# Recurrence log sums in row tiles of 32 positions, and an address directive moved ahead of the experts

### What is the reference?

```python
q, f_logit, i, g = jnp.split(x @ w_in, ...)
f = lower_bound + (1.0 - lower_bound) * jax.nn.sigmoid(f_logit)
log_f, k = jnp.log(f), 1.0 - f
# S_t = diag(f_t) S_{t-1} + k_t i_t^T ;  o_t = S_t^T q_t, in chunks:
b = jnp.cumsum(gb, axis=-2)
decay = jnp.exp(where(causal, b[t] - b[s], -inf))
scores = einsum('bhtk,bhsk,bhtsk->bhts', qb, kb, decay)
o = einsum('bhts,bhsv->bhtv', scores, ib) + einsum('bhtk,bhkv->bhtv', qb * jnp.exp(b), state)
```

### What was edited?

The tables for the levels 32, 16, 8 and now 4 are cut into blocks of 32 positions, the one for level 64 into blocks of 64. For each chunk there are four products of 32 rows and 128 columns, each from its own 32 positions into its own PSUM bank, and two of 64 rows and 64 columns; two of 128 rows and 128 columns remain. One exponential of 4 x 128 columns and one of 4 x 256 follow, once all four banks are filled, into new buffers. Level 4 goes through these sums, so the gate products g45, g3 and g23 and what used them are gone; the products with k and q are five and one per head, where they were four and one. In front of `experts` stands an address directive (slot 68 of 256, with the padding jumped over), and the one behind `experts` (slot 128) is gone.

```diff
-SUMMED = 4
+SUMMED = 5
+TWO, ONE = 0, 1
+RT, RB = 4, 32
+INNER = (SUMMED - 1) * TC * RB
...
+    tiles = [np.concatenate([a[b:b + n, b:b + n] for b in range(0, P, n)])
+             for a, n in zip(spans[1:SUMMED] + spans[:1], [RB] * (SUMMED - 1) + [P // 2])]
...
 # GpSimd, for each head
-                        nc.gpsimd.tensor_tensor(four[:, :, :, 0:2], two[:, :, :, 0:2], by, ALU.mult)
-                        nc.gpsimd.tensor_tensor(four[:, :, :, 2:4], eights(k)[:, :, :, 2:4],
-                                                g3[:, h].rearrange("p (c b) r -> p c b r", c=TC), ALU.mult)
-                        pool.wait_ge(*drained(("E", l, h, 2)))
-                        for i, m in enumerate(LEVELS[:SUMMED]):
...
+                        pool.wait_ge(*drained(("E", l, h, RT - 1)))
+                        for i in range(SUMMED):
+                            e = side(h, i, 0)
+                            nc.gpsimd.tensor_tensor(e, e, side_of(kT, h, i, 0), ALU.mult)
...
 # TensorE, for each head
+                        for i in range(RT):
+                            free(("E", l, h, i))
                         for c in range(TC):
-                            key = ("E", l, h, c)
-                            free(key)
-                            nc.tensor.matmul(bank(key), lfh[c], spans[:, 0:HB], start=True, stop=True).then_inc(bank_filled, 1)
-                        key = ("E", l, h, 2)
-                        free(key)
-                        nc.tensor.matmul(bank(key, P), lfh[0], spans[:, HB:HB + P], start=True, stop=True)
-                        nc.tensor.matmul(bank(key, P, P), lfh[1], tri, start=True, stop=True).then_inc(bank_filled, 1)
+                            for i in range(RT):
+                                at = slice(i * RB, (i + 1) * RB)
+                                to = bank(("E", l, h, i), INNER).rearrange("p (v c x) -> p v c x", v=SUMMED - 1, c=TC)[:, :, c, :]
+                                nc.tensor.matmul(to, lfh[c][at], inner[at], start=True, stop=True)
+                        half = P // 2
+                        for c in range(TC):
+                            for i in range(2):
+                                at = slice(i * half, (i + 1) * half)
+                                last = nc.tensor.matmul(bank(("E", l, h, i), half, INNER + c * half), lfh[c][at], outer[at],
+                                                        start=True, stop=True)
+                                if c:
+                                    last.then_inc(bank_filled, 1)
+                        nc.tensor.matmul(bank(("E", l, h, 2), P, INNER), lfh[0], to_edge, start=True, stop=True).then_inc(bank_filled, 1)
+                        nc.tensor.matmul(bank(("E", l, h, 3), P, INNER), lfh[1], tri, start=True, stop=True).then_inc(bank_filled, 1)
...
 # TensorE, for each layer
+                pe.addr_align(256, offset=BRANCH_SLOT, max_nops=0)
                 experts(l)
-
-                pe.addr_align(256, offset=128, max_nops=0)
                 runs = more_path(pe, l, runs, experts_more)
...
 # ScalarE, for each head
-                        for c in range(TC):
-                            key = ("E", l, h, c)
-                            drain(key, qk[:, h % 2, c, 0:4, :], bank(key).rearrange("p (i t) -> p i t", i=4), ACT.Exp)
-                        key = ("E", l, h, 2)
-                        drain(key, qk[:, h % 2, :, CROSS, :], bank(key, T).rearrange("p (c t) -> p c t", c=TC), ACT.Exp)
+                        act.wait_ge(*filled(("E", l, h, RT - 1)))
+                        nc.scalar.activation(edges[:, h % 2], psum[:, 0:RT, INNER:INNER + P], ACT.Exp)
+                        nc.scalar.activation(levels[:, h % 2].rearrange("p v (c i x) -> p i (v c) x", c=TC, i=RT),
+                                             psum[:, 0:RT, 0:INNER].rearrange("p i (g x) -> p i g x", x=RB),
+                                             ACT.Exp).then_inc(drained_by["A"], RT)
...
 # VectorE, before the heads
-                v.tensor_copy(g45[:, :, :, 0], gate[:, :, :, 4])
-                v.tensor_tensor(g45[:, :, :, 1], gate[:, :, :, 4], gate[:, :, :, 5], ALU.mult).then_inc(products_made, 1)
...
 # VectorE, for each head
-                        v.tensor_tensor(eights(four)[:, :, :, 4:6], eights(q)[:, :, :, 4:6], by, ALU.mult)
-                        v.tensor_tensor(eights(four)[:, :, :, 6:8], eights(two)[:, :, :, 6:8],
-                                        by[:, :, :, 1:2].to_broadcast([P, TC, P // 8, 2]), ALU.mult)
-                        dve.wait_ge(*drained(("E", l, h, 2)))
...
+                        dve.wait_ge(*drained(("E", l, h, RT - 1)))
+                        for i in range(SUMMED):
+                            e = side(h, i, 1)
+                            v.tensor_tensor(e, e, side_of(qT, h, i, 1), ALU.mult)
```

More of the change, by code:

```diff
@@ L39 @@
 NW = T // W
+BRANCH_SLOT = 68
 GU = 4
@@ L96 @@
 DIRECT = 3
-SUMMED = 4
-CROSS, FOUR, TWO, ONE, NL = SUMMED, SUMMED + 1, SUMMED + 2, SUMMED + 3, SUMMED + 4
+SUMMED = 5
+TWO, ONE = 0, 1
 NM = len(LEVELS) - DIRECT
+RT, RB = 4, 32
+INNER = (SUMMED - 1) * TC * RB
+SPAN_AT = (0, (SUMMED - 1) * RB, (SUMMED - 1) * RB + P // 2, (SUMMED - 1) * RB + P // 2 + P)
 def constants():
@@ L128, in constants @@
         n += a.shape[1]
-    tables = np.concatenate(spans[:SUMMED] + [i > j] + [sum(masks[:DIRECT + 1])] + masks[DIRECT + 1:], 1).astype(np.float32)
+    tiles = [np.concatenate([a[b:b + n, b:b + n] for b in range(0, P, n)])
+             for a, n in zip(spans[1:SUMMED] + spans[:1], [RB] * (SUMMED - 1) + [P // 2])]
+    tables = np.concatenate(tiles + [i > j] + [sum(masks[:DIRECT + 1])] + masks[DIRECT + 1:], 1).astype(np.float32)
     return np.concatenate([np.asarray(a, np.float32) for a in parts.values()], 1), at, tables
@@ L246, in plan @@
             for h in range(HH):
-                for b in range(3):
+                for b in range(RT):
                     f.add(("E", l, h, b), b, "A")
                 if h:
-                    f.add(("X", l, h - 1), 3, "A")
+                    f.add(("X", l, h - 1), 7, "A")
                     for c in range(TC):
@@ L351, in build @@
         hgrn_sums = region(extra, 7168, [4, KD // 2, P])
-        g45 = region(extra, 9216, [HH, T // 8, 2])
-        g3 = region(extra, 9728, [HH, T // 8, 2])
-        g23 = region(extra, 10240, [HH, T // 8])
         hgrn_parts = region(extra, 0, [2, KD // 2, HB])
@@ L369, in build @@
         tables = region(work, TABLES_AT, [TABLES.shape[1]])
-        spans = tables[:, 0:(SUMMED + 1) * P]
-        masks = tables[:, (SUMMED + 1) * P:]
-        qk = region(extra, 0, [2, TC, NL, P])
+        inner, outer, to_edge = (tables[:, a:b] for a, b in zip(SPAN_AT, SPAN_AT[1:]))
+        masks = tables[:, SPAN_AT[-1]:]
+        levels = region(extra, 0, [2, SUMMED - 1, T])
+        edges = region(extra, 2048, [2, RT, P])
+        qk = region(extra, 3072, [2, TC, 2, P])
         scT = region(extra, 4096, [2, 3, P])
@@ L454, in build @@
         odd_ready, level_picked = sem("odd_ready"), sem("level_picked")
-        products_made, two_ready = sem("products_made"), sem("two_ready")
         pad_set, y_conv = sem("pad_set"), sem("y_conv")
@@ L499, in moe_used, with side, side_of @@
             return unit_used, NQ * QU * l + v + 1
+        def side(h, i, s):
+            if i == 0:
+                return edges[:, h % 2, s, :].rearrange("p (b m) -> p b m", m=LEVELS[i])
+            return levels[:, h % 2, i - 1, :].rearrange("p (b s m) -> p b s m", s=2, m=LEVELS[i])[:, :, s, :]
+        def side_of(t, h, i, s):
+            return t[:, h, :].rearrange("p (b s m) -> p b s m", s=2, m=LEVELS[i])[:, :, s, :]
         def mix_used(l, m):
@@ L720, in _ @@
                         nc.gpsimd.tensor_tensor(e[:, :, :, 0], fours(k)[:, :, :, 0], fours(f)[:, :, :, 1], ALU.mult)
[L721 to L727, removed]
-                        nc.gpsimd.tensor_tensor(four[:, :, :, 0:2], two[:, :, :, 0:2], by, ALU.mult)
-                        nc.gpsimd.tensor_tensor(four[:, :, :, 2:4], eights(k)[:, :, :, 2:4],
-                                                g3[:, h].rearrange("p (c b) r -> p c b r", c=TC), ALU.mult)
-                        pool.wait_ge(*drained(("E", l, h, 2)))
-                        for i, m in enumerate(LEVELS[:SUMMED]):
[L733 to L736, removed]
+                        nc.gpsimd.tensor_copy(e[:, :, :, 1], fours(k)[:, :, :, 1])
+                        pool.wait_ge(*drained(("E", l, h, RT - 1)))
+                        for i in range(SUMMED):
+                            e = side(h, i, 0)
+                            nc.gpsimd.tensor_tensor(e, e, side_of(kT, h, i, 0), ALU.mult)
+                        e = edges[:, h % 2, 2, :]
                         nc.gpsimd.tensor_tensor(e, e, kT[:, h, 0:P], ALU.mult).then_inc(kd_ready, 1)
@@ L985, in hgrn @@
                         free(key)
-                        nc.tensor.matmul(bank(key, P), qk[:, g % 2, 0, CROSS, :], qk[:, g % 2, 1, CROSS, :],
```

(29 more changed lines are left out.)

### Where does the old version spend its time?

One profiled execution on the slowest core, in us unless ns is written; L12 is line 12 of the kernel. 1 busy time (PEld: TensorE's weight loads), 2 busy tenths in 40 slices (PEclk: granted clock), 3 DMA queues, 4 the chain that ended last, 5 costly groups with the idle time before them and its releaser, 6 DMA issues.

```text
span 1452.3 us, 18533 instructions
## 1 busy us (share of the span) xinstructions
PE 1309.4 (90%) x7726; PEld 737.7 (51%) x7726; DVE 365.1 (25%) x941; ACT 303.9 (21%) x755; POOL 97.9 (7%) x178
## 2 busy tenths in 40 slices
PE   8999988879999999888799999888779999988875
PEld 7855633423564765343338856334228765533431
DVE  1442311103616824111020223111021451311103
ACT  0241312112222313222120003121110241222210
POOL 2221000000002510000000000000010130000000
PEclk9999999999999999999999999999999999999998
DMA  9756699999745039999998838999997355899995
GB/s 323 276 228 273 254 430 426 428 427 415 317 140 207 1 153 420 428 428 426 428 420 365 343 137 307 429 427 428 427 414 285 140 231 232 310 429 426 427 427 239
DMA packets 36776, 481.94 MB, mean 332 GB/s; under 512 B 4417, under 2 KB 4737, under 8 KB 6865
## 3 DMA queue, kind: packets, MB, share of 16 engines
q1 hardware_dynamic: 35424, 478.12, 79.8%
q0 software_dynamic: 1120, 2.09, 0.7%
q10 hardware_dynamic: 144, 0.46, 0.1%
HBM read 479.54 MB, written 1.05 MB: 331 GB/s over the span
## 4 chain that ended last, share of the span: by engine, by line
PE 76%; DMA 14%; DVE 4%; ACT 3%; issue 2%; POOL 1%; another core or an unknown queue 0%; SPq 0%; DVEq 0%; POOLq 0%
PE psum L801 15%; PE psum L1100 12%; DMA ring<-in_units 10%; PE psum L832 8%; PE psum L860 8%; PE psum L1060 7%; PE psum L1132 6%; PE psum L1140 6%; DMA memory<-in_units 3%; ACT memory L1266 2%; PE psum L760 2%; PE psum L840 1%; DVE memory L1978 1%; PE psum L1221 1%; ACT memory L1468 1%
## 5 line engine op out<-in xcount | busy, mean ns | idle before, releaser
L801 PE MATMUL psum<-memory,ring 128*128 128x256 f32 x1024 | 224.1, 381 | 1.9 <-DMA ring<-in_units 1.4
L801 PEld LDWEIGHTS psum<-memory,ring 128*128 128x128 f32 x1024 | 195.3, 191 | 29.8 <-DMA ring<-in_units 1.8
L1060 PE MATMUL psum<-memory,x 128*128 128x128 f32 x1024 | 131.6, 282 | 35.0 <-ACT memory L1266 35.0
L1140 PE MATMUL psum<-memory 128*128 128x512 f32 x240 | 119.0, 618 | 42.9 <-DVE memory L1978 22.8
L1060 PEld LDWEIGHTS psum<-memory,x 128*128 128x128 f32 x1024 | 120.4, 193 | 73.5 <-issue 70.6
L1100 PE MATMUL psum<-ring,memory 128*32 128x512 f32 x1152 | 135.1, 608 | 14.2 <-DMA ring<-in_units 14.0
L1266 ACT ACTIVATE memory<-psum,affine_t 128x128 f32<-128x128 f32 x312 | 117.3, 457 | 146.0 <-PE psum L1060 130.5
L1973 DVE TENSOR_TENSOR memory<-memory,psum 128x256 f32<-128x256 f32 x32 | 13.5, 421 | 461.0 <-ACT memory L1456 461.0
L860 PE MATMUL psum<-ring,memory 128*128 128x512 f32 x256 | 112.4, 594 | 1.4 <-DVE memory L1549 0.9
L1100 PE MATMUL psum<-memory 128*32 128x512 f32 x896 | 104.3, 606 | 5.2 <-DMA memory<-in_units 5.1
L1140 PEld LDWEIGHTS psum<-memory 128*128 128x128 f32 x240 | 40.6, 189 | 124.5 <-DVE memory L1978 49.1
(11 more groups left out here) (235 smaller groups left out, 1146.4 us busy)
## 6 DMA issues: line engine op xcount, KB each, us to landing
ring<-in_units SPq DMA_DIRECT2D x129, 2048.0 KB, 25.4
memory<-in_units SPq DMA_DIRECT2D x88, 2048.0 KB, 26.0
memory<-in_units SPq DMA_DIRECT2D x16, 1024.0 KB, 27.4
ring<-in_units SPq DMA_DIRECT2D x4, 512.0 KB, 9.7
memory<-in_const SPq DMA_DIRECT2D x3, 448.0 KB, 30.6
x<-in_x SPq DMA_DIRECT2D x2, 512.0 KB, 4.0
out<-x SPq DMA_DIRECT2D x2, 512.0 KB, 2.6
memory<-in_tables SPq DMA_DIRECT2D x1, 576.0 KB, 31.6
```

What stands on the lines that cost most here:

```text
L801: last = nc.tensor.matmul(bank(key, T, s * T), w[:, 2 * m + s, k, :], xT[:, k, :], start=(k == 0), stop=(k == KD - 1))
L1060: last = nc.tensor.matmul(psum[:, to, (at + i) * P:(at + i + 1) * P], x[:, c, k * P:(k + 1) * P], sel[:, par, c, :], start=(c == 0), stop= ...
L1140: last = nc.tensor.matmul(psum[:, 4 + NH * c + h, :], hT[:, FC + c, :], y_sb[:, h * HB:(h + 1) * HB], start=False, stop=last_quad, skip_gr ...
```

### How fast was the old version?

| what | us |
|---|---|
| median of 3 runs | 1455.32 |
| lowest, highest | 1452.92, 1455.94 |
| profiled execution, its own time | 1454.19 |
| its span | 1452.3 |
| TensorE busy | 1309.4 (90%) |
| VectorE busy | 365.1 (25%) |
| ScalarE busy | 303.9 (21%) |
| GpSimd busy | 97.9 (7%) |

### Did it help?

New time over old: 0.9972, so close to no change.

| what | before | after |
|---|---|---|
| median us | 1454.95 (16 runs) | 1451.17 (16 runs) |
| lowest, highest | 1452.35, 1458.73 | 1447.04, 1453.75 |
| ratio, 95% interval | | 0.9972 [0.9963, 0.9981] |
| profiled execution, span | 1454.19, 1452.3 | 1451.81, 1450.0 |
| recurrence: end of the projections to the last values, us | 48.70 | 54.03 |

The kernel became 3.8 us faster, 0.28% by the ratio. The two lower lines are differences of times in the chains, and they go in opposite directions: the recurrence, which the row tiles were made for, is 5.3 us longer, and the layer's end is 7.8 us shorter.

The account below looks back on a forecast made before the run. The prediction took TensorE to bound the recurrence at 6.54 us per head, VectorE next. Saving 5.9 us over eight heads, less about 1 us, gave about 5 us; with 4 us for the directive, it forecast 1446.5 us, between 1439 and 1454.

Parts of the forecast that it names:

- a faster recurrence: Recurrence, eight heads: 5.9 us saved by shorter sums, less about 1 us for the exponentials' waits, net about 5 us.
- Row tiles that overlap like column tiles: TensorE's log sums per head: overlap would cut 2.16 us to about 1.1, or 1.4 with shape switching and weight loads.
- I take 5.8 us per head: Recurrence: TensorE needs 5.8 us per head instead of 6.54, VectorE stays near 5.7 as second limit; 5.9 us saved.
- About 1 us before the first head and at the end: Recurrence's start and end: exponentials wait for all four banks and one is 1,024 wide, costing about 1 us.
- The stall of 5.50 us in issue: End of the third layer's experts: moving the directive ahead probably removes TensorE's stop, worth 5.5 us, counted as 4 us.
- somewhat over half: The chance given that moving the directive removes the 5.5 us stop at the third layer's end; 4 us counted.
- It may return elsewhere: Caveat on the directive's move: the 5.5 us stop at the third layer's end might reappear at another place.

### Why the prediction had the direction and not the size

The change made the kernel 3.8 us faster (1451.17 against 1454.95 us), because it took an address directive and its padding away from the end of each layer's experts; at the third layer's end TensorE had stood still there for 5.50 us. With this move alone the kernel took 1446.54 us, 9.65 us less than the kernel before beside it (1456.19 us). The row tiles gave part of that back: in the changed kernel the recurrence grew from 48.70 to 54.03 us. With the row tiles alone, and the directive left behind the experts, the kernel took 1465.9 us, 9.7 us more: the recurrence was 4.5 us longer, and a second layer's end stopped too, which cost 7.0 us.

The forecast was 1446.5 us, with its greater part, 5 us, from a faster recurrence and 4 us from the directive. So the direction of the whole came out right because of the smaller of the two terms. The larger one had the wrong sign. That 1451.17 us is as near to the forecast as it is, is in part luck: the two errors went against each other.

- **Row tiles that overlap like column tiles bring the sums from 2.16 to about 1.4 us: mis-sized.** The sixteen instructions on 32 rows took 0.66 us, 0.041 us each, against 0.11 us for a full one of the same 128 columns: they overlap 2.7 times. The eight on 64 rows and 64 columns took 0.59 us, 0.074 us each, where a full-height instruction of 64 columns (the L1012 of the changed kernel, 0.17 us for two) takes 0.085: 1.15 times, hardly any overlap. The first full product behind the tiles took 0.42 us, the next one 0.22. The sums came to 1.88 us per head, so 0.28 us per head was to be had, not 0.74. The Trainium skill, "TensorEngine Tiling (Array Packing)", section Overview, Theoretical Speedup, gives up to four times for a small dimension of at most 32 and up to two for one of at most 64. This trace stays below both.

- **"I take 5.8 us per head", with TensorE and VectorE as the only limits: failed.** Heads took about 6.27 and 7.2 us in turn. The diff had moved the cross-chunk product into the PSUM bank of the values, so TensorE waited there until VectorE had read the values of two heads before: three waits, 2.2 us. The forecast counted engine time and did not follow the bank list in the diff. With the values copied out early by ScalarE, all heads took 6.27 us, the waits were gone, and the recurrence fell from 54.03 to 50.72 us. VectorE was near its limit, as forecast (8.22 of 10 us busy), but did not set the pace.

- **About 1 us before the first head and at the end, for the exponentials that wait for four banks: mis-sized.** From the end of the projections to the third head's sums it took 13.50 us against 9.42, 4.1 us more. The sums of every head now fill the same four banks at once, so TensorE waited 1.2 and 1.8 us, and behind that the granted clock was 0.66 over 10 us. Fillers in those waits held it at 1.00 and brought the start to 11.39 us, so about 2.1 us of the 4.1 are the clock. In the kernel before, the only wait of this stretch was 0.9 us and the clock stayed at 1.00.

- **The stall of 5.50 us in issue probably goes, and counts 4 us: right in kind, too small.** The 4 us are nearer to three quarters of 5.5 than to the "somewhat over half" that they were said to be. The six fillers behind the stop, also on the chain (5.46 us at a granted clock of 0.50, otherwise 2.8), were not counted. From the start of the experts' last eight instructions to the next transposes it took 12.88 us before and 5.09 after, 7.8 us less. The interval of the run with the move alone, 7.7 to 12.2 us, just holds that. Beyond it, 1.7 us of difference between the profiles stand in the fourth layer, where 128 matmul instructions of one projection took 29.56 us in the kernel before (granted clock 0.91 over 1120 to 1140 us) and 27.87 us with the directive moved alone. The kernel with the values copied out early has no stop and took 29.56 us there too, so these 1.7 us are not shown to be the directive's.

- **"It may return elsewhere": it did not.** In front of the experts the padding left no stop above 0.3 us.

What causes the stop was narrowed down by runs. The same slot for the conditional path without padding beside it cost nothing (1451.4 us, as with the whole change); no directive at all was as good as the moved one (1446.63 us); and with the row tiles and the old directive a second layer's end stopped too (4.72 and 5.47 us), though the code at that end was the same. So it is the padding in front of the conditional path, and not at every place. Why it stops TensorE is not shown. One trace of it stands in the profile's DMA rows: in each of the three long stops the queue marked "instruction" moved one packet of 0.02 MB, at 1081.9 us in the kernel before and at 763.5 and 1094.2 us with the row tiles alone, and TensorE went on 2.6 to 3.0 us later. At the third layer's end in the changed kernel, with the directive moved alone and with none, the last such packet came 5 us or more ahead of the fillers, and there was no stop. So a late fetch of instructions is the likely cause; that the padding makes it late is argued and not shown. The Trainium skill, "Runtime: NRT & Kernel Launch", section Instruction fetch mechanics, says that a taken branch whose target lies outside what has been loaded must wait for a fetch. The idle stretches of 4.72 to 5.50 us with no semaphore to wait for agree with that. The jump over padding in front of the experts, which cost at most 0.3 us, shows that a jump by itself need not be dear.

Of the difference between the two profiles one part is probably chance: the changed kernel's profile came to the recurrence 2.5 us later, after a transfer that landed late in front of the projections (a wait of 2.0 us there, and a granted clock of 0.88 behind it); the profile of the kernel with the row tiles alone has 1.3 us there, as the kernel before.

### What carries over to other kernels?

When a change needs more PSUM banks, list for each bank who filled it last and who must have read it, before counting engine time: here a shared bank (3.3 us) and a start on four banks at once (4.1 us) cost more than the faster products gave (0.28 us for each of eight heads). Where "issue" of several us stands on the critical chain, the program's layout may be the cost: try the kernel without its alignment directive before tuning where the directive points. A wait of one or two microseconds on TensorE is to be priced with the clock behind it, by the rows at both clocks.

### What did the runs show of the hardware?

- Padding behind a directive, right in front of a conditional path that is not taken, stopped TensorE for 4.72 to 5.50 us at three of six layers' ends; the directive in front of the experts, 2,353 instructions earlier, cost at most 0.3 us.
- The granted clock of 0.66 over 470 to 480 us came after waits of 1.2 and 1.8 us on TensorE; with fillers in them it was 1.00. With the row tiles alone the same waits were followed by the lower clock a little later (0.81 over 470 to 472 us, 0.50 over 472 to 474): the second head's sixteen instructions on 32 rows still took 0.73 us, against 1.24.
- Instructions on 32 rows and 128 columns overlapped 2.7 times, on 64 rows and 64 columns 1.15 times.
- An exponential of 128x1024 out of four banks took 1.02 us (mean 1018 ns), one of 128x512 597 ns.
